# Permuting the slots of gathered token rows over the partitions in a routed expert layer

### What is the reference?

```python
eid = g_idx * EXPERTS_PER_GROUP + e_idx          # two experts per token
combine = jnp.sum(one_hot(eid, N_EXPERTS) * wts[..., None], axis=1)
for e in range(N_EXPERTS):
    hdn = silu(t @ w_gate_e[e]) * (t @ w_up_e[e])
    out = out + combine[:, e:e + 1] * (hdn @ w_down_e[e])
...
h = h + (p @ w_ple) * sigmoid(rmsnorm(h, g_ple) @ w_ple_gate)
y = rmsnorm(h, g_final)
```

### What was edited?

`iota_s` holds, in every partition, the slot number that each of 128 columns stands for. Before it counts 0 to 127. After, it is filled by a three-level pattern: column 64a + 8b + c stands for slot 64a + b + 8c. Slots 0 to 7 of a half go to columns 0, 8, 16, ... 56, slots 8 to 15 to columns 1, 9, ... 57, and so on. The one-hot rows `sel`, `slot1` and `slot2` are comparisons with `iota_s`, so the table of tokens per slot, the partitions that a gather writes and the columns of the scatter follow; each expert keeps its half. No other instruction changes.

```diff
-            g.iota(iota_s, [[1, P]], base=0, channel_multiplier=0, allow_small_or_imprecise_dtypes=True)
+            g.iota(iota_s, [[CAP, 2], [1, 8], [8, 8]], base=0, channel_multiplier=0, allow_small_or_imprecise_dtypes=True)
```

### What did one profiled run look like?

How to read it: one execution, slowest core, us unless ns; L and a number is a source line. 1 busy time by engine, 2 the same in 40 slices (tenths; PEclk the granted TensorE clock), 3 DMA queues, 4 the chain that set the end, 5 groups by cost and what they waited for, 6 DMA issues and landing times.

```text
span 547.3 us, 7196 instructions
## 1 busy us (share of the span) xinstructions
PE 516.4 (94%) x2667; PEld 336.6 (61%) x2667; DVE 238.8 (44%) x696; ACT 163.6 (30%) x384; POOL 86.4 (16%) x106
## 2 busy tenths in 40 slices
PE   4999999999899899989899899999999999979993
PEld 3788888886676688878764335353443535335882
DVE  1799897663766964522442003031121303013643
ACT  3211311014348789522422111020201010104433
POOL 5001061802414334530000100000000000000000
PEclk9999999999899999999999999999999999999997
DMA  8933334497896989799648999999999999998002
GB/s 335 296 138 135 146 147 150 137 266 232 229 303 202 355 277 416 260 410 422 261 154 300 400 414 418 418 416 423 413 422 418 417 417 422 418 414 364 2 1 79
DMA packets 37714, 162.06 MB, mean 296 GB/s; under 512 B 6557, under 2 KB 13533, under 8 KB 23472
## 3 DMA queue, kind: packets, MB, share of 16 engines
q1 hardware_dynamic: 27216, 140.28, 66.6%
q0 software_dynamic: 5920, 18.96, 9.7%
q10 hardware_dynamic: 4544, 2.37, 1.7%
HBM read 155.06 MB, written 8.84 MB: 299 GB/s over the span
## 4 chain that ended last, share of the span: by engine, by line
PE 71%; SPq 12%; DVE 5%; DMA 4%; ACT 2%; issue 2%; POOL 2%; DVEq 0%; POOLq 0%; ACTq 0%
PE ps L1053 23%; SPq L452 12%; PE ps L1317 11%; PE ps L1157 10%; PE ps L1348 6%; PE ps L1393 5%; DMA ea<-in_w_moe 4%; PE ps L1297 3%; PE ps L1220 1%; PE ps L1262 1%; PE ps L1020 1%; POOL ring L588 1%; PE ps L1255 1%; DVE cat L1477 1%; PE ps L1044 1%
## 5 line engine op out<-in xcount | busy, mean ns | idle before, releaser
L1053 PE MATMUL ps<-u,ring 128*128 128x264 f32 x640 | 143.9, 386 | 0.0
L1053 PEld LDWEIGHTS ps<-u,ring 128*128 128x128 f32 x640 | 121.4, 190 | 21.5 <-issue 0.8
L1317 PE MATMUL ps<-ring,xraw 128*64 128x512 f32 x328 | 82.7, 593 | 1.0 <-DMA ring<-in_w_moe 1.0
L1847 DVE TENSOR_TENSOR xraw<-xraw,ps 128x512 f32<-128x512 f32 x8 | 5.5, 687 | 152.1 <-PE ps L1317 152.1
L1157 PE MATMUL ps<-cat,ring 128*128 128x264 f32 x256 | 58.0, 387 | 1.5 <-DVE cat L1691 1.5
L1317 PEld LDWEIGHTS ps<-ring,xraw 128*64 128x64 f32 x328 | 27.5, 137 | 46.7 <-issue 42.6
L1157 PEld LDWEIGHTS ps<-cat,ring 128*128 128x128 f32 x256 | 48.4, 190 | 10.6 <-DVE cat L1691 1.9
L1348 PE MATMUL ps<-ring,xraw 128*64 128x512 f32 x176 | 50.0, 596 | 0.7 <-ACT xraw L963 0.7
L689 POOL DMA_INDIRECT xbc<-u_rows,slot_tok x8 | 8.0, 1000 | 215.8 <-DVE slot_tok L1844 215.8
L611 POOL TENSOR_TENSOR glu<-asg 128x256 f32<-128x256 f32 x8 | 21.4, 2669 | 95.2 <-ACT asg L762 95.2
L1839 DVE TENSOR_TENSOR h<-h,ps 128x264 f32<-128x264 f32 x64 | 27.2, 428 | 11.7 <-PE ps L1297 11.1
(11 more groups left out here) (333 smaller groups left out, 687.3 us busy)
## 6 DMA issues: line engine op xcount, KB each, us to landing
ring<-in_w_moe SPq DMA_DIRECT2D x63, 1024.0 KB, 19.8
ring<-in_w_in SPq DMA_DIRECT2D x20, 1024.0 KB, 5.5
ring<-in_w_out SPq DMA_DIRECT2D x8, 1024.0 KB, 8.1
cat<-in_w_moe SPq DMA_DIRECT2D x5, 1024.0 KB, 24.5
u<-in_w_moe SPq DMA_DIRECT2D x5, 1024.0 KB, 19.3
xbc<-in_w_moe SPq DMA_DIRECT2D x5, 1024.0 KB, 21.5
hs<-in_w_moe SPq DMA_DIRECT2D x6, 768.0 KB, 19.1
ring<-in_state_s POOLq DMA_DIRECT2D x8, 512.0 KB, 10.5
```

The costliest lines, as they stand in the source:

```text
L1053: ins = mm(ps[:, BANK[n], 0:T], wv[:, k, q * P:(q + 1) * P], u[:, k, :], start=(k == 0), stop=(k == KD - 1))
L1317: ins = mm(ps[e * CAP:(e + 1) * CAP, gu, :], xg[:, 4 * hf + k, e * CAP:(e + 1) * CAP], quarter(j, k), start=(hf == 0 and k == 0), stop=(hf ...
```

### How fast was the old version?

| what | us |
|---|---|
| median of 3 runs (lowest, highest) | 549.03 (546.83, 549.94) |
| the profiled execution: its own time | 549.05 |
| the profiled execution: span | 547.3 |
| PE busy | 516.4 (94%) |
| DVE, ACT, POOL busy | 238.8, 163.6, 86.4 |
| 360 to 395 us: PE busy, DMA share of 16 engines | 35.00 of 35.00, 1.02 at 417 GB/s |
| 465 to 487 us: PE busy, DMA share of 16 engines | 19.09 of 22.00, 1.02 at 415 GB/s |
| gathers: number, issue to landing (least, median, most) | 8; 7.2, 7.9, 8.9 |

### What was predicted before the run?

The prediction took the DMA engine last with its weights as the bound. Two more rows on the fullest engine in seven gathers at 0.17 us lose 2.3 us; it expected 550.3 us, without a written sum, range 546.3 to 553.5.

### Did it help?

Change in run time: +0.51%.

The changed kernel takes 550.63 us (median of 22 runs, 549.65 to 556.23), the kernel before 548.30 us (median of 22). The ratio is 1.0051, with a 95% interval from 1.0037 to 1.0065: 0.5% slower. Ratios here compare undisturbed runs alone and are not ratios of the medians, which would give 1.004. The two kernels have the same instructions on every engine.

A forecast was written before the change was run, and what follows sets the result against it.

The forecast's parts named there:

- the border of 0.5%: Whole kernel time: chance 0.53 of staying within 0.5%, 0.30 of slower by more, 0.17 of faster by more.
- its own sum: Gathers in the weight stream: 2 rows more on the fullest engine, 7 gathers, 0.17 us per row, 2.3 us lost.
- What bounds the stretch: Last expert step: the DMA engine last with its weights decides; PE caps any gain at about 6 us.
- Who owns which partition: Gathers: an engine owns two runs of four partitions, 32 apart; the change then loses 2.3 us.
- runs of eight: Gathers: if an engine owned eight adjacent partitions, its rows would drop from 8 to about 5 per gather, 3.6 us gained.
- Dealing partitions out one by one: Gathers: if partitions went to engines singly, the change would lose about 3.5 us.
- The price of a row: Gathers: each fetched row takes 0.17 us of one engine, from 176 rows at 6.2% of 16 engines over 30 us.
- the 6 us at which PE would have stopped it: Last expert step: PE's own pace would end its first matmuls at 484.4 us, not 490.85, capping gains at about 6 us.
- The fullest engine as the one that ends last: Gathers: the engine with most rows sets the loss; it rises from about 5.7 to 7.6 rows per gather, 2.3 us.
- The rival that the forecast feared: End of the weight stream: an engine owns eight adjacent partitions, hidden by engines of unequal speed; 545.4 us, no chance of its own.

### Why was the prediction right in sign and near in time, and where its steps failed?

The main cause: the new order puts most of the gathered rows (383 of 459, by a count of the rows that each engine owns) on half of the DMA engines, and in a stretch that is paced by transfers, the engine that is last decides. The sixteen increments of a late weight tile's semaphore, taken as one landing per engine, spread over 5.1 us before, and after they form two crowds of eight, the later one 5.8 us behind the earlier by their means. The last landing is 5.3 us behind the mean of all instead of 2.1, and PE's last expert step resumes 3.4 us later. The time rose by a factor of 1.0051 (1.0037 to 1.0065), some 2.8 us; 550.3 us was forecast and 550.63 us measured, on the border of 0.5% that the forecast took to be likelier not crossed. How near the two times lie is partly luck. The forecast stood only 1.3 us above the 549.03 us then known for the kernel before, though its own sum was a loss of 2.3 us, and it gave no working for the difference; and over 22 runs the kernel before came out at 548.30 us.

- **What bounds the stretch: right.** The forecast read from the chain of waits that a weight tile ends last in the last expert step. With no row fetched, the kernel took 543.84 us in the new order and 544.69 us in the old, 0.7% below the kernel before. The rows, 1.2% of all bytes (1.88 of 162.06 MB), do lie on the path, and without them the new order costs nothing.
- **Who owns which partition: right, and now shown by rivals that fell.** The forecast reckoned its loss with an engine that owns two runs of four partitions, 32 apart, and not a run of eight, because the stream's end in the trace of before was too steep for runs of eight. Runs of eight would have made the change even (33 rows on the fullest engine instead of 56) and faster. Dealing partitions out one by one fell to another order, which sends the first 32 slots of a half to its partitions 0 to 15 and 32 to 47: it left the fullest engine by that rule at 36 rows, bunched the runs of four (54 rows on the fullest), and took 550.73 us, a ratio of 1.0049. An order that is even over the runs of four (33 rows on the fullest) kept the time (1.0004) and narrowed the landings to 3.3 us. One rule was not tried by an order of its own: pairs of partitions, dealt out to 16 engines in turn. By it the changed order and the one with partitions 0 to 15 and 32 to 47 are bunched too (56 and 54 rows on the fullest), but the order that is even over the runs of four would leave 18 to 39 rows and set its eight late landings about 2 us behind its eight early ones by the rows alone (an estimate: 15.6 rows at the 0.13 us found below). They stand 1.3 us behind, less than the 1.6 and 1.9 us without any rows, which speaks against it. The Trainium skill (DMA: Bandwidth & Descriptors, The descriptor swizzle) gives the owner as 8 * (partition >> 6) + ((partition >> 2) & 7) for a transfer to 128 partitions. These runs agree for the gather too: by it the changed order leaves 46 to 50 rows on eight engines and 4 to 14 on the others, and the landings form two crowds of eight.
- **The price of a row: too high.** The forecast took 0.17 us of an engine per 4 KB row, the time that its packets were busy. Beside the weights a row costs less: from the start of the fifth step, the mean landing comes 3.7 us later with rows than without in the old order (109.28 less 105.54 us), for 28.7 rows per engine, 0.13 us per row. Between the two crowds of the changed kernel it is 5.8 us for 38.4 rows (47.9 less 9.5, the means counted for the two groups), 0.15 us. In the order with the first 32 slots on partitions 0 to 15 and 32 to 47, with the same two means, it is 5.0 us, 0.13 us. So without rows the last landing of this tile came only 4.2 us sooner in the old order (3.7 us in the mean, and 0.5 us less behind it), and leaving out all rows gained 3.2 to 4.1 us and not the 6 us at which PE would have stopped it.
- **The fullest engine as the one that ends last: too simple.** The forecast of 2.3 us was about 2 rows more on the fullest engine in each of seven gathers. The count is 10 rows, 40 to 50, which at 0.13 to 0.15 us is 1.3 to 1.5 us, less than the 2.8 us measured. So the sum came near because rows and a price that were both too high offset what it left out. Two things show that the fullest engine's rows alone don't set the last landing. Without any rows the sixteen landings already lie 2.7 to 3.1 us apart. And the changed order, with 50 rows on its fullest engine, had its last landing 5.3 us behind the mean, while the order with the first 32 slots on partitions 0 to 15 and 32 to 47, with 54 rows, had it 4.2 us behind. Bringing the fullest engine from 40 rows to 33 gained nothing that the device times show, where about 1 us was expected, though PE resumed 1.0 us sooner in the profiled execution. The reading that fits is that the few fullest engines of before weren't those that lag anyway, while eight full engines are likely to include one. The trace doesn't name the engines, so this last reading is argued and not shown.
- **The rival that the forecast feared: fell.** Runs of eight hidden in the tail by engines of unequal speed would have given 545.4 us. Without rows the landings do lie apart, but by 3 us, not the 9.5 us that runs of eight needed. And they don't drift apart, as unequal speeds would make them: in the old order without rows a weight tile's landings spread over 3.1 us at 337 us and still over 3.0 us at 498 us, with weights streaming all the while. Half of that spread came in one step, from 1.5 us for the tile complete at 333 us. A packet of the instruction queue, 16 KB in 1.1 us, began at 334.6 us; that it is the cause is not shown.

### What carries over to other kernels?

Where a stream of transfers paces a kernel, count the bytes of each small side transfer per DMA engine, not their sum: the same 1.88 MB cost 0.5% more when half the engines carried most of them. Before an order of partitions is chosen to balance engines, find out which partitions an engine owns; it took other orders to show it here. Whether engines are balanced can be read from one trace, in the shape of the stream's end and the sorted landings of one late tile. Here a fall to half throughput that lasted 2.6 us went with two groups of engines with unequal work.

### What did the runs show of the hardware that was not expected?

An indirect gather that fetches nothing isn't free: two of them still make 288 packets (0.5% of 16 engines over 30 us), and a gather without rows takes 7.3 us in the median from issue to landing, against 7.9 us in the kernel before and 8.4 us in the changed one, where seven of the eight gathers bring 35 to 103 rows. So the time to landing hardly tells how many rows came.

With no rows at all, the sixteen shares of one late weight tile landed over 2.7 us in the new order and 3.1 us in the old. The mean landing of that tile doesn't care for the order of rows: counted from the start of the fifth step it is 109.2 us, give or take 0.1 us, in the kernel before, the changed one and the two other orders that were tried.
